# Own-row blocks ahead of the norm, mixes by scaled copies, and 512-column values in the projection stage of a hybrid layer

**Profile.** How to read it: one execution, slowest core, us unless ns; L and a number is a source line. 1 busy time by engine, 2 the same in 40 slices (tenths; PEclk the granted TensorE clock), 3 DMA queues, 4 the chain that set the end, 5 groups by cost and what they waited for, 6 DMA issues and landing times. The chain is left out here.

```text
span 624.8 us, 14041 instructions; the slowest of 8 cores (619.5 to 624.8 us)
## 1 busy us (share of the span) xinstructions
PE 565.3 (90%) x5966; PEld 438.1 (70%) x5966; DVE 454.1 (73%) x770; ACT 274.0 (44%) x393; POOL 109.1 (17%) x89
## 2 busy tenths in 40 slices
PE   5778899899979998999988999999999969999994
PEld 2246675577757777899976777777784448888872
DVE  3794346989998979299915666766654589899975
ACT  3354134546344442112013444433354276777764
POOL 0294020511624161120100111110110000000000
PEclk9699999899989998999999999999999999999998
DMA  8708710207271548822330044334156699999920
GB/s 229 237 2 183 188 34 1 101 1 208 46 214 40 139 106 210 271 103 56 81 135 4 3 137 135 102 110 138 37 140 178 240 308 350 344 346 347 334 83 34
DMA packets 55726, 93.00 MB, mean 149 GB/s; under 512 B 17200, under 2 KB 37712, under 8 KB 51312
## 3 DMA queue, kind: packets, MB, share of 16 engines
q1 hardware_dynamic: 55664, 92.10, 48.3%
HBM read 80.03 MB, written 12.06 MB: 147 GB/s over the span
## 5 line engine op out<-in xcount | busy, mean ns | idle before, releaser
L138 PE MATMUL acc<-h_hi,w_hi 128*128 128x512 f32 x224 | 93.0, 415 | 7.8 <-POOL h_lo L572 3.8
L139 PE MATMUL acc<-h_hi,w_lo 128*128 128x512 f32 x224 | 89.9, 401 | 0.0
L140 PE MATMUL acc<-h_lo,w_hi 128*128 128x512 f32 x224 | 89.5, 400 | 0.0
L568 POOL TENSOR_TENSOR w_lo<-w_raw,w_hi 128x1024 fp32r<-128x1024 f32 x18 | 45.6, 2533 | 167.4 <-ACT w_hi L400 167.4
L138 PEld LDWEIGHTS acc<-h_hi,w_hi 128*128 128x128 f32 x224 | 43.4, 194 | 28.9 <-issue 13.5
L140 PEld LDWEIGHTS acc<-h_lo,w_hi 128*128 128x128 f32 x224 | 43.6, 195 | 9.7
L139 PEld LDWEIGHTS acc<-h_hi,w_lo 128*128 128x128 f32 x224 | 43.7, 195 | 8.3
L1858 DVE TENSOR_TENSOR w_lo<-x_then_keys_and_values,w_hi 128x2048 fp32r<-128x2048 f32 x15 | 34.1, 2289 | 5.7 <-ACT w_hi L1740 5.7
L138 PE MATMUL acc<-w_hi,h_hi 128*128 128x256 f32 x128 | 36.4, 284 | 0.0
L139 PE MATMUL acc<-w_hi,h_lo 128*128 128x256 f32 x128 | 36.2, 283 | 0.0
L140 PE MATMUL acc<-w_lo,h_hi 128*128 128x256 f32 x128 | 36.2, 283 | 0.0
(11 more groups left out here) (333 smaller groups left out, 1434.0 us busy)
## 6 DMA issues: line engine op xcount, KB each, us to landing
w_units<-w_units SPq DMA_DIRECT2D x17, 1024.0 KB, 13.0
x_then_keys_and_values<-w_units SPq DMA_DIRECT2D x16, 1024.0 KB, 14.2
w_raw<-w_in SPq DMA_DIRECT2D x31, 512.0 KB, 4.5
rwkv_factors<-bias_then_factors SPq DMA_DIRECT2D x16, 512.0 KB, 7.3
work_then_factors<-rwkv_factors SPq DMA_DIRECT2D x32, 256.0 KB, 4.1
x_then_keys_and_values<-xT SPq DMA_DIRECT2D x16, 256.0 KB, 8.5
w_units<-w_units SPq DMA_DIRECT2D x8, 512.0 KB, 4.5
x_then_keys_and_values<-w_units SPq DMA_DIRECT2D x8, 512.0 KB, 5.0
```

What stands on the lines that cost most here:

```text
L138: pe.matmul(out, a_hi, b_hi, start=first, stop=False)
L139: pe.matmul(out, a_lo, b_hi, start=False, stop=False)
L140: return pe.matmul(out, a_hi, b_lo, start=False, stop=last)
L568: pool.tensor_tensor(w_lo[:, f % RING, :], w_raw[:, j % RAW, :], w_hi[:, f % RING, :].bitcast(F32), ALU.subtract).then_inc(w_split, 1)
```

**Old kernel.**

- measured, median of 2 runs: 636.03 us (628.28 and 643.79)
- the profiled execution: 626.34 us, span 624.8 us on its slowest core
- spans of the 8 cores: 619.5 to 624.8 us
- TensorE busy: 565.3 us (90%)
- VectorE busy: 454.1 us (73%)
- ScalarE busy: 274.0 us (44%)
- GpSimd busy: 109.1 us (17%)
- granted TensorE clock, slowest core: 0.977

**Computes.**

```python
h = rms_norm(x, norm_mix_pre)            # x * rsqrt(mean(x*x) + 1e-6) * gain
z = h @ w_in                             # 1024 x 1024 rows by 12 groups of columns
z_rwkv, z_dsa = z[..., :RWKV_COLS], z[..., RWKV_COLS:]
# RWKV part: mixes each row with the row before
z_prev = pad(z_rwkv, one row)[:-1]
z_rwkv = z_rwkv + (z_prev - z_rwkv) * mu
r, zw, k, v, za, zg = split(z_rwkv)
decay = exp(-exp(w_log(zw))); a = sigmoid(a0 + za @ a2); g = sigmoid(zg) @ g2
kk = k * k_k;  kk = kk / norm(kk);  k = k * (1 + (a - 1) * k_a)
# a scan over the rows with (r, decay, k, v, kk, a); group norm; times g
# DSA part: q, k, v, index queries qi, index key ki, index weights wi
score = sum_h relu(qi_h . ki / 8) * wi_h      # per row, 256 best keys are kept
# attention over the kept keys with a relative bias; then w_out, an FFN, a gate
```

**Modification.** All 13 own-row blocks are placed first. They multiply x times the gain, without 1/rms, as soon as x has landed, and VectorE multiplies their sums by 1/rms of the rows when it evicts them. The sums of squares are laid out in four groups of 32 partitions, so that root and reciprocal run on 128x128 elements instead of 128x512, and small products spread the result back. The first full block follows all own-row blocks; before, its first half came ahead of them. The mix of a row with the one before is made of two scaled copies of ScalarE from PSUM and one addition; for v the two copies are ScalarE's and the addition GpSimd's. ScalarE also makes `1 + (a-1)*k_a`, and exponentials of the sum before a row are read from the shifted sum. The values are multiplied as 512 columns for each 128 rows, with eight PSUM banks.

```diff
+R0, G, QI0, AQ0 = 0, PAIRS, PAIRS + 1, 2 * PAIRS + 1
+OWNS = 3 * PAIRS + 1
+KI, WA, PAIR0 = 0, 1, 2
...
+            def gain_own(b):
+                act.wait_ge(x_loaded[1][b], 16)
+                act.activation(h_own[:, b, :], x[:, b, own_and_before], ACT.Copy, scale=gain[:, b:b + 1]).then_inc(h_own_ready, 1)
...
-                    if n == 0:
-
-                        need(act, kk_ready, p)
-                        act.activation(zk[:, 1:], src, ACT.Copy).then_inc(copied, 1)
...
+                        need(act, k_mixed, p)
+                        act.activation(zk[:, 1:], src, ACT.Copy, scale=less[:, p, MU_K:MU_K + 1])
+                        act.activation(shifted_k[:, 1:SEQ + 1], src, ACT.Copy, scale=pars[:, p, MU_K:MU_K + 1]).then_inc(copied, 1)
...
+                act.activation(mix, a, ACT.Identity, bias=less[:, p, K_A:K_A + 1], scale=pars[:, p, K_A:K_A + 1]).then_inc(rate_mixed, 1)
...
-                act.activation(e_before, before, ACT.Exp, scale=-KAPPA).then_inc(exped, 1)
+                act.activation(by_chunk(e_before)[:, :, 1:], by_chunk(csum)[:, :, 0:CHUNK - 1], ACT.Exp, scale=-KAPPA).then_inc(exped, 1)
...
+            def scale_v(p):
+                if p:
+                    act.wait_ge(stored, p * STORED)
+                act.activation(fac[:, V_T, :], zv[:, 0:SEQ], ACT.Copy, scale=pars[:, p, MU_V:MU_V + 1]).then_inc(v_scaled, 1)
+                act.wait_ge(v_scaled, 2 * p + 1)
+                act.activation(zv[:, 1:], zv[:, 1:], ACT.Copy, scale=less[:, p, MU_V:MU_V + 1]).then_inc(v_scaled, 1)
...
-                pool.tensor_tensor(v, zv[:, 0:SEQ], zv[:, 1:], ALU.subtract).then_inc(v_shifted, 1)
-                pool.wait_ge(v_shifted, 2 * p + 1)
-                pool.tensor_tensor(v, v, par[:, MU_V:MU_V + 1].broadcast_to([P, SEQ]), ALU.mult).then_inc(v_shifted, 1)
-                pool.wait_ge(v_shifted, 2 * p + 2)
-                pool.tensor_tensor(v, v, zv[:, 1:], ALU.add).then_inc(v_mixed, 1)
...
+                pool.tensor_tensor(v, zv[:, 1:], v, ALU.add).then_inc(v_mixed, 1)
...
+                        last = three(pe, values_ps[t], hi[:, at, t * P:(t + 1) * P], lo[:, at, t * P:(t + 1) * P], w_hi[:, s, w], w_lo[:, s, w], v == 0 and b == 0, v == PAIRS - 1 and b == 1)
...
+            multiply_own(0, [(b, functools.partial(spread_norm, 0, 1, b - 4)) for b in range(4, 8)])
             spread_bias(4)
+            multiply_own(1)
             spread_bias(5)
+            multiply_own(2)
             spread_bias(6)
+            multiply_own(3, [(2 * b + 1, functools.partial(sum_squares, 0, b)) for b in range(KB // 2)])
             spread_bias(7)
...
+            multiply_own(G, [(b, functools.partial(spread_norm, 1, 0, b - 4)) for b in range(4, 8)])
+            for j in range(QI0, OWNS):
+                multiply_own(j)
+            multiply(KI)
             multiply(WA)
...
+                multiply(f + 2, [(KB, functools.partial(low_ranks, p)), (2 * KB - 2, functools.partial(spread_kk, p, 0)), (2 * KB - 1, functools.partial(spread_kk, p, 1))])
+                multiply(f + 3, [(KB, functools.partial(project_gate, p))])
...
+            scale(0, 1, range(0, 4))
+            pair_squares(dve, 0, range(0, 2))
+            scale(0, 1, range(4, KB))
+            pair_squares(dve, 0, range(2, KB // 2))
...
+            evict_shifted(0, slice(0, 3))
+            invert(1, 0)
+            scale(1, 0, range(0, 4))
+            evict_shifted(1, slice(3, QI0))
+            scale(1, 0, range(4, KB))
...
+            def mix_k(p):
+                dve.wait_ge(copied, PAIR0 + 2 * p + 1)
+                dve.tensor_tensor(k, zk[:, 1:], shifted_k[:, 0:SEQ], ALU.add).then_inc(k_mixed, 1)
+                dve.wait_ge(k_mixed, p + 1)
+                dve.tensor_scalar(kk, k, pars[:, p, K_K:K_K + 1], None, ALU.mult).then_inc(kk_ready, 1)
```

More of the change, by code:

```diff
@@ L196, with ring_place @@
 FAC_RING = 3
[L199 to L205, removed]
+def ring_place(f):
+    return OWNS + f - 1
 def find_bit(dve, link, kept, compared, n):
@@ L249, in project @@
         hidden, compared = x[:, KB // 2 + 1, :], index_keys[:, 0:HALF].bitcast(BF16)
[L250 removed]
+        compared_last = zk[:, 1:1 + HALF].bitcast(BF16)
         equal, rank = csum, sq
         one, allowed = [ctx.sb(n, [P, 1], F32) for n in ("one", "ties_kept")]
[L253 to L258 removed]
+        e_neg, e_before, mix = rate, before, sq
+        by_chunk = lambda v: v.rearrange("p (c t) -> p c t", t=CHUNK)
+        zki, first_raw = csum, sq
+        root, own_inv = [kept.mask[:, h * GROUP:(h + 1) * GROUP] for h in range(NH)], kept.mask[:, 2 * GROUP:2 * GROUP + SHIFTED]
+        z_own = kk[:, 0:(PAIRS + 1) * SHIFTED].rearrange("p (j c) -> p j c", c=SHIFTED)
+        index_queries, weights = fac[:, V_T, 0:PAIRS * P].rearrange("p (b t) -> p b t", b=PAIRS), ctx.sb("index_weights", [P, HEADS], F32)
         positive = [csum, sq]
@@ L302, in _, with wait_raw @@
+        def wait_raw(eng, f):
+            if f == KI:
+                eng.wait_ge(first_loaded, 16)
+            else:
+                eng.wait_ge(w_loaded[ring_place(f) % RAW], 16 * (ring_place(f) // RAW + 1))
         @block.sync
         def _(sp):
[L304 to L312, removed]
@@ L314, in load_parameters, with load_ring @@
-            def load_parameters(p):
-                for dst, name in ((pars, "pair"), (w2a2s, "w2a2"), (g2s, "g2")):
-                    sp.dma_start(dst[p % 2][:, :], io[name][p]).then_inc(pars_loaded[p % 2], 16)
+            def load_ring(at, src):
+                past = at - RAW
+                if past >= OWNS:
+                    sp.wait_ge(w_split, past - OWNS + 2)
+                elif past >= 0:
+                    sp.wait_ge(own_multiplied, past + 1)
+                sp.dma_start(w_raw[:, at % RAW, :], src).then_inc(w_loaded[at % RAW], 16)
@@ L318, in store_lower, with load_own, load_full, load_pair @@
+            def load_own(j):
+                load_ring(j, io["w_in"][j])
+            def load_full(f):
+                load_ring(ring_place(f), io["w_in"][OWNS + f])
+            def load_pair(p):
+                for dst, name in ((w2a2s, "w2a2"), (g2s, "g2")):
+                    sp.dma_start(dst[p % 2][:, :], io[name][p]).then_inc(pair_loaded[p % 2], 16)
             def store_lower(p):
@@ L322, in store_lower, with load_x @@
                     sp.dma_start(lower[p, at, :, :].rearrange("m r k -> r m k"), chunk_lower.rearrange("p (m w) -> p m w", w=N)[at, :, of:of + BLOCK]).then_inc(lower_stored, 16)
+            def load_x(h, b):
+                sp.dma_start(x[:, b, cut[h]], io["xT"][:, b, cut[h]]).then_inc(x_loaded[h][b], 16)
             for dst, name in ((table, "bias"), (onehot, "onehot")):
                 sp.dma_start(dst, io[name]).then_inc(bias_loaded, 16)
[L327 to L333, removed]
@@ L334, in _ @@
-            load_w(2)
+            sp.dma_start(gain[:, :], io["gain"]).then_inc(gain_loaded, 16)
+            for b in range(KB):
+                load_x(1, b)
+            load_own(0)
+            load_own(1)
+            for b in range(KB // 2):
+                load_x(0, b)
+            load_own(2)
+            for b in range(KB // 2, KB):
+                load_x(0, b)
+            sp.dma_start(pars[:, :, :], io["pair"].rearrange("q p n -> p q n")).then_inc(pars_loaded, 16)
+            for j in range(RAW, QI0):
+                load_own(j)
@@ L339, in _ @@
+            load_pair(0)
+            load_pair(1)
+            sp.wait_ge(bias_copied, HEADS)
+            for h in range(HEADS):
+                sp.dma_start(sk[h].rearrange("(r c) -> r c", c=BVEC + 1)[:, 0:BVEC], vec[:, h, :]).then_inc(skewed, 16)
+            for j in range(AQ0, OWNS):
+                load_own(j)
             sp.dma_start(kept.tab[:, :], io["table"][:, CB:]).then_inc(kept.tab_loaded, 16)
             sp.dma_start(kept.ln[:, :, :], io["ln"]).then_inc(kept.ln_loaded, 16)
[L341 to L347, removed]
+            for f in range(WA, FULLS):
+                load_full(f)
+                if f == PAIR0 + 1:
@@ L381, in _, with pair_squares @@
             sp.wait_ge(inverses_stored, 16 * 4 * (N // BLOCK))
-        def pair_squares(eng, h):
-            for b in range(KB // 2):
+        def pair_squares(eng, h, which):
+            for b in which:
                 other = squares[h][KB // 2 + b]
@@ L514, in _ @@
             round_w(WA)
-            copy(QI0)
+            act.wait_ge(w_split, KI + 1)
+            act.wait_ge(less_ready, 1)
             copy(KI)
@@ L519, in _ @@
             act.activation(sd[:, :], mv[:, :, 1], ACT.Sqrt, bias=kept.eps[:, 0:1]).then_inc(ki_rooted, 1)
-            def copy_and_round(j):
-                if j < BLKS:
-                    copy(j)
-                    if is_full(j):
-                        round_w(next((b for b in range(j + 1, BLKS) if fulls_before(b) == fulls_before(j) + RING and is_full(b)), BLKS))
             copy_and_round(WA)
-            copy_and_round(G)
             act_wg()
+            act.wait_ge(padded, 1)
```

(111 more changed lines are left out.)

408 lines of the change are left out of this document (171 added, 237 removed).

**After the run.** The edit cost 13.9% of the run time.

The changed kernel takes 715.75 us (median of 9 runs) against 628.5 us (median of 8) for the kernel before: a ratio of 1.139, 95% interval 1.137 to 1.141. It is 87 us slower, where 615 us had been predicted.

What follows compares the result with a forecast made beforehand. TensorE was taken to bound the projection stage. Removed work of 17 us and 7 us of waits, less 2 coming back, gave 22; less 9 at the start, 13: from about 628 to 615 us, 604 to 628 in 8 of 10 cases.

Steps and rivals of the forecast that it cites:

- the waits of the pairs: TensorE's waits in the pairs, 7.3 us for the squares and 2.7 us for a copy: 7 of these 10 go.
- The strongest way to the other side: ScalarE rounds weights late in each pair, TensorE waits 3 us four times, the start slips 5 more: about 632 us.
- The start: Before the first full block: second scaling ends near 52 us, first full block begins about 56: 9 us lost.
- VectorE's slack: At the projection stage's end: just 7 us, but VectorE moves earlier with the loop, taking back at most a few us.
- The removed work: Nine own-row blocks of about 1.9 us leave the stretch between the full blocks: 17 us gained.
- The wide values: In value blocks, 96 products at 0.117 us become 48 at 0.22, about 11 us either way: no gain.

**Why the prediction was wrong.**

**The main cause is GpSimd's queue.** In the changed kernel GpSimd adds the scaled copies of v before it splits the second weight block of each pair. The copies come late in ScalarE's order, behind a product that TensorE makes at the end of the first block and behind the copies of that block. So TensorE stood still for 14.4, 14.4, 14.4 and 12.9 us, 56.1 us in all, with a weight that ScalarE had rounded 28.7 us before GpSimd turned to the addition (146.81 to 175.46 us in the first pair). With only these two GpSimd instructions exchanged the kernel took 656.5 us instead of 715.75, and the waits were 0.7 us. In the kernel before, a weight split stood behind v's mix as well, but the mix read a plain copy of v, which waited for no product of the pair, and TensorE never waited for a split weight there.

**The step that failed: the waits of the pairs.** The prediction counted TensorE's waits and let 7 of their 10 us go, since VectorE loses operations. In their place stood 56.1 us of a wait that the kernel before did not have. The prediction counted the work of each engine and not what each instruction of the new order waits for. The wait for the squares did not shrink either: it was 7.3 us before, 10.7 in the changed kernel (2.1 of that growth, in the first pair, had been forecast), and 12.4 with GpSimd's order mended. The wait of 2.7 us for a copy did go.

**The strongest way to the other side was of the right kind and far too small.** The prediction named late weights, because of ScalarE's new copies, at 3 us four times. They were late four times, by 14 us. That ScalarE rounds them late was not it: with all its operations kept in the same order the waits went.

**The start: right that it is lost, mis-sized.** Predicted was an end of the second scaling near 52 us and a start of the first full block at 56, a loss of 9 us. Measured: scaling from 52.0 to 61.3 us, first full block at 89.4, and the first pair reached 34 us later than before (148.08 us against 113.95). Three terms were missing.
- The eight bias stores stood ahead of the last four own-row loads: one wait of 16.5 us. With the stores behind the loads alone, the kernel took 697.6 us, 18.2 less, and the first full block started at 72.9.
- The second norm came 11 us later than before. With both orders mended (GpSimd splits first, the stores stand behind the loads) the kernel took 643.75 us. With the squares of the second half of x made ahead of the first scaling on top of that, the second norm and the first full block came 8 us earlier in the median over the cores, and the kernel took 636.7 us. With the small products that spread 1/rms issued together instead, the second norm came 5.5 us earlier and the first full block 2, for a time of 638 to 641 us.
- Own-row products ran at a lower clock. The granted clock was 0.55 and 0.60 in 40 to 60 us of the changed kernel; the level of 1.2 GHz is 0.5. In the kernel before it was 1.00 there. Products that took 277 ns on average took 371. TensorE had been busy all the time from 20 to 38 us, at a clock of 1.00, and for 3.3 of the 6 us from 38 to 44, at 0.74. The page "TensorE: Matmul & The Clock Gate" of the Trainium skill, Part 1, says that the clock has two levels and that the half-rate one is the default, which activity releases. The trace agrees in the pairs: the clock was 0.77 in a stretch with TensorE busy for 18 of 32 us and 0.93 with 30 of 32. It does not show why the clock stayed low for so long at the start, with TensorE busy for 17.9 of the 20 us from 40 to 60. How much of the loss at the start is clock alone was not run.

**VectorE's slack: misjudged.** VectorE was said to take back no more than a few us, as it moves earlier with the loop. It does not move earlier. Its part of the pairs begins about when TensorE reaches the first pair, and from there it needs about as long as before, while TensorE needs 14 to 15 us less. Medians over the eight cores, in us:

| | before | both orders mended | and the squares first | or the spreading together |
|---|---|---|---|---|
| first pair's squares start | 110.7 | 130.2 | 122.0 | 128.1 |
| from there to TensorE's end | 204.1 | 189.0 | 190.4 | 189.4 |
| from there to VectorE's end | 198.4 | 194.5 | 198.7 | 197.5 |
| the next stage starts | 316.1 | 328.2 | 321.2 | 327.0 |

So what is lost before the first pair comes back at the end of the stage nearly whole, and what TensorE gains behind it turns into waiting for VectorE (6.2, 9.2 and 7.7 us, against 1.2). With the squares first TensorE was done 3.4 us earlier than before, and the next stage still started 5 us later. VectorE lost operations, but it waited 16 to 21 us for the blocks that it inverts, where it had waited 9 to 11. What holds up those blocks is shown in part only: issuing the last factor stores ahead of one load shortened VectorE's wait by 3.7 us and TensorE's by 1.7 (639.5 us).

**The removed work: right as work, not as time.** Nine own-row blocks did leave the stretch between the full ones, seven of them from the part behind the first pair's squares. With both orders mended TensorE needed 15 us less for that part (12.5 on the slowest core), about the 13 us that the seven cost at 1.9 us each. Within the three periods from the first pair's squares to the last pair's it gained only 1.6 us on the slowest core (97.7 to 96.1), though three blocks had left them, as the waits for the squares grew by 5.1 us. And the seven blocks were paid at the start instead: even with the squares first, the first pair came 11 us later than before.

**The wide values: right.** Products of 512 columns start every 0.225 us after (178 in 40 us, 360 to 400 us), 10.8 us for the 48 of a block; before, 96 products of 256 columns took about 11.2 us a block.

What remains open of the result: with both orders mended the kernel was still 2.5% slower than before, with the squares first as well 1.3%. The late first pair and VectorE's end account for 12 of the 15.7 us in the first case and 5 of the 8.5 in the second; the rest comes behind the stage. A kernel with all edits together was not run.

**What to carry to other kernels.**

When work moves between engines, write down for each engine the list of instructions in order with what each waits for, and look for an instruction that feeds the busiest engine and stands behind one whose inputs come late; GpSimd, busy for 13% of the span, cost 56 us this way. The same holds for the queue that issues transfers: a block of stores that nobody needs yet belongs behind the loads that somebody waits for. And work moved to the front delays all engines that are fed by what it displaces: look up which engine ends the stage, when its part begins and how much slack it has, before you count the gain of the first one. Last, where two kernels differ by a few us, read the same milestone on all cores: on the slowest cores alone the spreading together seemed to bring the first full block 6.9 us forward, over the eight cores it was 2.

**What the runs showed of the hardware.**

- An idle TensorE costs a little more than its wait. A pair of the changed kernel had 14.4 us of waiting and a clock of 0.77 and 0.87 in its two parts; with the wait gone the clock was 0.93 and the pair took 32.6 us instead of 48.1, which is 15.5 us less for a wait of 14.4. The eight small products at the start of the next stage took 1.97 us after a wait of 6.2 us, and 1.09 us in the kernel before, after a wait of 1.2 us.
- VectorE squares a 128x512 piece from SBUF in 0.69 us, but every second one takes 1.75 us while GpSimd makes the low parts of x; its scaling of the same size, with one operand now in PSUM, stays at 0.68 us in the same stretch (4 in 2.71), where the one with both in SBUF took 1.3 us (8 in 10.60). The page "SBUF — State Buffer" of the Trainium skill, section "SBUF: two separate sides", states that a VectorE operation with two SBUF inputs and a GpSimd operation that reads SBUF lock each other out of a shared pair of ports. The trace agrees, in the rows of the kernel with both orders mended (start us, us, engine, line, operation):

```profile
33.48 2.71 DVE L806 SCALAR_TENSOR_TENSOR x_then_keys_and_values<-x_then_keys_and_values,gain,ps_norm_and_w_and_g 128x512 f32<-128x512 f32 x4
...
34.96 6.31 POOL L597 TENSOR_TENSOR h_lo<-x_then_keys_and_values,h_hi 128x512 fp32r<-128x512 f32 x4 [1.95 <-ACT h_hi L443]
...
38.39 1.75 DVE L416 TENSOR_TENSOR work_then_factors<-x_then_keys_and_values 128x512 f32<-128x512 f32 x1
```

- A load of 512 KB that lands in 4.9 us at the median took 16.3 us (median of three, issued from 60 to 80 us) behind eight stores of the bias; between 60 and 80 us of the changed kernel the DMA engines were busy all the time (share 1.05) and moved only 156 GB/s, against 332 GB/s at 10 to 20 us, with a share of 1.00.
